# First stage of a two-block transformer kernel: modulation by column-tiled matmuls, squares added in pairs, ctx behind x

## What was changed

The modulation is no longer computed by VectorE. The host lays the first 2048 columns of w_ada out as eight tiles, one for each width tile k, with 128 shift and 128 scale columns each (`w_ada_first`, 1 MB a tile). TensorE multiplies each by a stationary of 32 columns (`cond_pad`, two of them the conditions), in four column tiles at a time: output partitions 32j to 32j + 31 sum width tiles j and j + 4. VectorE copies the row out, two small matmuls with `pick` add the four parts and turn them into columns, and VectorE adds the bias. This runs two tiles ahead of the products of tile k. Squares of x are added in pairs by VectorE, so that four matmuls sum them instead of eight. x arrives in four DMAs ahead of the modulation weights; the ctx tile, its norm and its split come behind x. The product order is staggered (`stage`): unit s begins at tile s and catches up; the fifth group is the decay. The decay matmuls of ctx move behind unit 5 of `pe_qkv`. The norm and the scale are one VectorE instruction, the shift is added in ScalarE's rounding, and GpSimd no longer multiplies x. Small computations for later layers move to the end of `dve_qkv`; several semaphores are merged.

```diff
-            sp.dma_start(cond[:, :, :], dram["conditions"].unsqueeze(0).broadcast_to([P, 2, D])).then_inc(S["small_in"], 16)
+            sp.dma_start(cond_col[:, :, :], dram["cond_cols"]).then_inc(S["small_in"], 16)
+            for i in range(4):
+                sp.dma_start(x_all[:, 2 * i:2 * i + 2, 0:T], dram["x"][:, 2 * i:2 * i + 2, :]).then_inc(S[f"x_in{i}"], 16)
             sp.dma_start(vec[:, :], dram["vectors"]).then_inc(S["vec_in"], 16)
 
-            def ada(a):
-                if a >= 4:
-                    sp.wait_ge(S["ada1_used"], a - 3)
-                sp.dma_start(ada1_w[a % 4][:, :], dram["w_ada"][a // 2 + KC * (a % 2)]).then_inc(S[f"ada_full{a % 4}"], 16)
-
-            for a in (0, 1):
-                ada(a)
-            sp.dma_start(x_all[:, :, 0:T], dram["x"]).then_inc(S["x_in"], 16)
-            ada(2)
-            sp.dma_start(x_all[:, :, T:TC], dram["ctx"]).then_inc(S["ctx_in"], 16)
-            for a in (3, 4, 5):
-                ada(a)
+            def ada(k):
+                if k >= 4:
+                    sp.wait_ge(S["ada1_used"], k - 3)
+                sp.dma_start(ada1_w[k % 4][:, :, :], dram["w_ada_first"][k]).then_inc(S[f"ada_full{k % 4}"], 16)
+
+            for s in range(4):
+                sp_unit(sp, s, 0, dram["w_qkv"][0, s])
+                ada(s)
             sp.dma_start(dd_raw[:, :], dram["w_decay"]).then_inc(S["dd_in"], 16)
+            for k in range(4, KC):
+                ada(k)
+            sp.dma_start(x_all[:, :, T:TC], dram["ctx"]).then_inc(S["x_in0"], 16)
             sp.wait_ge(S["const_step"], 1)
+            sp.wait_ge(S["dd_hi"], 1)
             for d in range(2):
                 sp.dma_start(w_up[16 * d:16 * d + 16, d, :, :], dram["w_dec_up"][d]).then_inc(S["dd_in"], 16)
-            for s in range(4):
-                sp_unit(sp, s, 0, dram["w_qkv"][0, s])
-                if s == 1:
-                    for a in (6, 7):
-                        ada(a)
-            for a in range(8, 16):
-                ada(a)
             for q in range(1, 4):
                 for s in range(4):
                     sp_unit(sp, s, q, dram["w_qkv"][q, s])
...
-        def pool_normalise(pool):
-
+        def pool_first(pool):
+
+            for s in range(4):
+                pool_lo(pool, s, 0)
             pool.wait_ge(S["dd_hi"], 1)
             pool.tensor_tensor(dd_lo[:, :], dd_raw[:, :], dd_hi[:, :].bitcast(F32), ALU.subtract).then_inc(S["dd_split"], 1)
-            for s in range(2):
-                pool_lo(pool, s, 0)
-            pool.wait_ge(S["norm_rstd"], 2)
-            for k in range(KC):
-                pool.tensor_tensor(x_all[:, k, :], x_all[:, k, :], rstd0[:, :], ALU.mult).then_inc(S["x_normed"], 1)
-                if k in (0, 1):
-                    pool_lo(pool, k + 2, 0)
...
-            for i, (ready, out, cols) in enumerate((("norm_sq", ps[:, 4, :], slice(0, T)),
-                                                    ("ctx_sq", ps[:, 5, 0:CTX], slice(T, TC)))):
-                for k in range(KC):
-                    pe.wait_ge(S[ready], k + 1)
-                    pe.matmul(out, ones[:, :], sq0[k % 2][:, cols], start=(k == 0), stop=(k == KC - 1))\
-                      .then_inc(S["sq0_mm"], 1)
-
-
-            pe.wait_ge(S["dd_split"], 1)
-            for k in range(KC):
+            def mod_sums(k):
+
+                pe.wait_ge(S[f"ada_full{k % 4}"], 16 * (k // 4 + 1))
+                if k == 0:
+                    pe.wait_ge(S["cond_ready"], 1)
+                if k == 1:
+                    pe.wait_ge(S["norm_rstd"], 1)
+                if k >= 2:
+                    pe.wait_ge(S["mod_row"], k - 1)
+                for t in range(2):
+                    for j in range(4):
+                        rows = slice(32 * j, 32 * j + 32)
+                        mm = pe.matmul(ps[rows, 5 - k % 2, 0:2 * P], cond_pad[:, j + 4 * t, :], ada1_w[k % 4][:, j + 4 * t, :],
+                                       start=(t == 0), stop=(t == 1), skip_group_check=True)
+                mm.then_inc(S["ada1_used"], 1)
+
+            def mod_turn(k):
+
+                pe.wait_ge(S["mod_row"], k + 1)
+                if k:
+                    pe.wait_ge(S["mod1_ready"], 2 * k - 1)
+                for n in range(2):
+                    mm = pe.matmul(ps[:, 7, 4 * k + 2 * n:4 * k + 2 * n + 2], mod_row[k % 2][:, n * P:(n + 1) * P], pick[:, :],
+                                   start=True, stop=True, skip_group_check=True)
+                mm.then_inc(S["mod_turned"], 1)
+
+            begun = set()
+
+            def pair(s, k):
+
                 pe.wait_ge(S["h_lo"], k + 1)
+                if s < 4:
+                    if s not in begun:
+                        pe.wait_ge(lo_done[s], 1)
+                    mm = products(pe, ps[:, s, :], s, k, h1_hi[:, k, :], h1_lo[:, k, :], s not in begun, k == KC - 1)
+                    if k == KC - 1:
+                        mm.then_inc(unit_done[s], 1)
+                else:
+                    if s not in begun:
+                        pe.wait_ge(S["dd_split"], 1)
+                    decays(ps[:, 6, :], k, h1_hi, h1_lo, s not in begun)
+                begun.add(s)
+
+            def decays(out, k, hi, lo, first):
+
                 wl, wh = dd_lo[:, k * P:(k + 1) * P], dd_hi[:, k * P:(k + 1) * P]
-                for out, hi, lo in ((ps[:, 6, :], h1_hi, h1_lo), (ps[:, 7, 0:CTX], hc_hi, hc_lo)):
-                    pe.matmul(out, wl, hi[:, k, :], start=(k == 0), stop=False)
-                    pe.matmul(out, wh, lo[:, k, :], start=False, stop=False)
-                    mm = pe.matmul(out, wh, hi[:, k, :], start=False, stop=(k == KC - 1))
+                pe.matmul(out, wl, hi[:, k, :], start=first, stop=False)
+                pe.matmul(out, wh, lo[:, k, :], start=False, stop=False)
+                mm = pe.matmul(out, wh, hi[:, k, :], start=False, stop=(k == KC - 1))
                 if k == KC - 1:
                     mm.then_inc(S["dd_mm"], 1)
-                for s in range(4):
-                    pe.wait_ge(lo_done[s], 1)
-                    mm = products(pe, ps[:, s, :], s, k, h1_hi[:, k, :], h1_lo[:, k, :], k == 0, k == KC - 1)
-                    if k == KC - 1:
-                        mm.then_inc(unit_done[s], 1)
+
+            def stage(k):
+
+                if k > 4:
+                    return [(s, k) for s in range(5)]
+                return [(s, k) for s in range(k)] + [(k, i) for i in range(k + 1)]
+
+            def pairs(some):
+                for s, k in some:
+                    pair(s, k)
+
+            for i in range(4):
+                pe.wait_ge(S["norm_pair"], i + 1)
+                pe.matmul(ps[:, 4, :], ones[:, :], sq0[2 * i][:, :], start=(i == 0), stop=(i == 3)).then_inc(S["sq0_mm"], 1)
+                if i == 2:
+                    mod_sums(0)
+            for k in (0, 1):
+                mod_turn(k)
+                mod_sums(k + 1)
+            for k in range(KC - 2):
+                work = stage(k)
+                if k:
+                    mod_sums(k + 2)
+                if k == 0:
+                    mod_turn(2)
+                    pairs(work)
+                else:
+                    pairs(work[:1])
+                    mod_turn(k + 2)
+                    pairs(work[1:])
+            pe.wait_ge(S["mod_row"], KC - 1)
+            for k in range(KC):
+                pe.wait_ge(S["ctx_sq"], k + 1)
+                pe.matmul(ps[:, 5, 0:CTX], ones[:, :], sqc[k % 6][:, :], start=(k == 0), stop=(k == KC - 1))\
+                  .then_inc(S["sq0_mm"], 1)
+            pairs(stage(6))
+            pairs(stage(7))
+
+        def pe_decay_ctx(pe):
+            pe.wait_ge(S["mod1_ready"], 2 * KC)
+            for k in range(KC):
+                wl, wh = dd_lo[:, k * P:(k + 1) * P], dd_hi[:, k * P:(k + 1) * P]
+                pe.matmul(ps[:, 7, 0:CTX], wl, hc_hi[:, k, :], start=(k == 0), stop=False)
...
-                pe.wait_ge(*((S["qkv_ctx_read"], u - 4) if u >= 6 else (S["qkv_lat_read"], u)))
+                pe.wait_ge(*((S["qkv_ctx_read"], u - 5 if u < 8 else u - 4) if u >= 6 else (S["qkv_lat_read"], u)))
                 for k in range(KC):
+                    if u == 4:
+                        pe.wait_ge(S["split_lo"], k + 1)
...
+                if u == 5:
+                    pe_decay_ctx(pe)
...
-            act.wait_ge(S["dve_step"], 3)
-            act.activation(lb_t[:, :], lb_t[:, :], ACT.Exp).then_inc(S["cond_ready"], 1)
             act.wait_ge(S["small_in"], 16)
-            act.activation(cond[:, :, :], cond[:, :, :], ACT.Silu).then_inc(S["cond_ready"], 1)
-            for i, (loaded, squared, cols) in enumerate((("x_in", "norm_sq", slice(0, T)), ("ctx_in", "ctx_sq", slice(T, TC)))):
-                act.wait_ge(S[loaded], 16)
-                for k in range(KC):
-                    if k >= 2:
-                        act.wait_ge(S["sq0_mm"], KC * i + k - 1)
```

(213 more changed lines are left out.)

56 lines of the change are left out of this document (21 added, 35 removed).

## The program it belongs to

```python
def modulate(h, shift, scale):
    return h * (1.0 + scale[:, None, :]) + shift[:, None, :]
...
mod_lat = jnp.split(jax.nn.silu(c) @ w_ada[l] + b_ada[l], 6, axis=-1)
mod_ctx = jnp.split(jax.nn.silu(c_ctx)[None, :] @ w_ada[l] + b_ada[l], 6, axis=-1)
sh1, sc1, gt1, sh2, sc2, gt2 = mod_lat
sh1c, sc1c, gt1c, sh2c, sc2c, gt2c = mod_ctx
pl = project(modulate(rmsnorm(x, g_mix[l]), sh1, sc1), w_in[l], w_dec_up[l], b_dec[l])
pc = project(modulate(rmsnorm(ctx, g_mix[l]), sh1c, sc1c), w_in[l], w_dec_up[l], b_dec[l])
...
# project: z = h @ w_in, split into q, k, v, g, dd (decay), and five more
```

## Where the time went without the edit

| | before |
|---|---|
| device time, median of 3 runs | 2335.5 us (2333.1 to 2338.34) |
| the profiled execution's own time | 2337.77 us |
| its span | 2336.1 us |
| PE busy, share of the span | 2211.3 us, 95% |
| DVE busy | 1056.3 us, 45% |
| ACT busy | 868.9 us, 37% |
| POOL busy | 915.0 us, 39% |
| PE busy from 0 to 100 us | 54.1 us |

### Profiler output for the unedited kernel

How to read it: one execution, slowest core, us unless ns; L and a number is a source line. 1 busy time by engine, 2 the same in 40 slices (tenths; PEclk the granted TensorE clock), 3 DMA queues, 4 the chain that set the end, 5 groups by cost and what they waited for, 6 DMA issues and landing times.

```text
span 2336.1 us, 28554 instructions
## 1 busy us (share of the span) xinstructions
PE 2211.3 (95%) x10196; PEld 1785.3 (76%) x10196; DVE 1056.3 (45%) x1421; ACT 868.9 (37%) x1296; POOL 915.0 (39%) x445
## 2 busy tenths in 40 slices
PE   3899999989998999999999999998999989999997
PEld 1787767668886888887757888886888877888886
DVE  7413566664444222223965333203578766333201
ACT  5313534552323222334244332223555544233222
POOL 5322133234445444443714444443333214444442
PEclk8999999999998999999999999999999999999999
DMA  6312121116552222233213322232221112222232
GB/s 237 110 62 71 38 72 63 46 57 237 177 204 81 99 99 95 78 95 105 72 37 108 99 99 90 81 99 90 73 73 54 54 36 92 99 97 99 78 95 70
DMA packets 64701, 217.33 MB, mean 93 GB/s; under 512 B 7008, under 2 KB 8160, under 8 KB 64384
## 3 DMA queue, kind: packets, MB, share of 16 engines
q1 hardware_dynamic: 64640, 216.52, 28.2%
HBM read 214.40 MB, written 2.10 MB: 93 GB/s over the span
## 4 chain that ended last, share of the span: by engine, by line
PE 66%; DVE 8%; ACT 4%; issue 3%; DVEq 0%; ACTq 0%
PE ps L473 20%; PE ps L475 20%; PE ps L474 20%; DVE hs L1845 1%; DVE acc L1608 1%; PE ps L767 1%; DVE hx L1809 1%; PE ps L864 1%; ACT L937 1%; DVE h_lo L1571 1%; DVE hd L1792 1%; DVE r_lo L1832 1%; DVE hlf L1818 0%; ACT h_hi L1128 0%; PE ps L858 0%
## 5 line engine op out<-in xcount | busy, mean ns | idle before, releaser
L361 POOL TENSOR_TENSOR w_lo<-w_raw,w_hi 128x1024 fp32r<-128x1024 f32 (+2 forms) x376 | 860.5, 2297 | 1367.1 <-ACT w_hi L929 1366.8
L473 PE MATMUL ps<-h_hi,w_lo 128*128 128x512 f32 x1920 | 757.4, 394 | 17.8 <-DVE h_lo L1571 5.6
L475 PE MATMUL ps<-h_hi,w_hi 128*128 128x512 f32 x1920 | 750.8, 391 | 0.0
L474 PE MATMUL ps<-h_lo,w_hi 128*128 128x512 f32 x1920 | 750.8, 391 | 0.0
L929 ACT ACTIVATE w_hi<-w_raw 128x1024 fp32r<-128x1024 f32 (+2 forms) x376 | 370.9, 995 | 509.9 <-PE ps L475 507.1
L473 PEld LDWEIGHTS ps<-h_hi,w_lo 128*128 128x128 f32 x1920 | 363.3, 189 | 101.8 <-DVE h_lo L1571 6.9
L475 PEld LDWEIGHTS ps<-h_hi,w_hi 128*128 128x128 f32 x1920 | 362.6, 189 | 76.5
L474 PEld LDWEIGHTS ps<-h_lo,w_hi 128*128 128x128 f32 x1920 | 363.0, 189 | 75.4 <-issue 1.3
L473 PE MATMUL ps<-gu_hi,w_lo 128*128 128x512 f32 x528 | 205.4, 389 | 0.0
L474 PE MATMUL ps<-gu_lo,w_hi 128*128 128x512 f32 x528 | 205.4, 389 | 0.0
L475 PE MATMUL ps<-gu_hi,w_hi 128*128 128x512 f32 x528 | 205.4, 389 | 0.0
(11 more groups left out here) (330 smaller groups left out, 2523.1 us busy)
## 6 DMA issues: line engine op xcount, KB each, us to landing
w_raw<-in_w_ffn_in SPq DMA_DIRECT2D x132, 512.0 KB, 3.2
ada_w<-in_w_ada SPq DMA_DIRECT2D x48, 512.0 KB, 4.7
w_raw<-in_w_hg SPq DMA_DIRECT2D x40, 512.0 KB, 3.2
w_raw<-in_w_ffn_out SPq DMA_DIRECT2D x48, 384.0 KB, 3.1
w_raw<-in_w_conv_gate SPq DMA_DIRECT2D x32, 512.0 KB, 3.2
w_raw<-in_w_merge SPq DMA_DIRECT2D x32, 512.0 KB, 4.9
w_raw<-in_w_ffn_out SPq DMA_DIRECT2D x48, 320.0 KB, 2.9
w_raw<-in_w_cp SPq DMA_DIRECT2D x20, 512.0 KB, 3.4
```

What stands on the lines that cost most here:

```text
L361: pool.tensor_tensor(w_lo[s][:, 0:n], raw[s][:, 0:n], w_hi[s][:, 0:n].bitcast(F32), ALU.subtract).then_inc(lo_done[s], 1)
L473: pe.matmul(out, wl, hi, start=first, stop=False)
L474: pe.matmul(out, wh, lo, start=False, stop=False)
L475: return pe.matmul(out, wh, hi, start=False, stop=last)
```

## Timing with the edit

About level: a run takes 0.26% less time than it did.

| | before | after |
|---|---|---|
| device time, median | 2337.64 us (12 runs) | 2332.2 us (12 runs) |
| lowest to highest | 2333.1 to 2340.35 us | 2329.16 to 2334.09 us |
| span of the profiled execution | 2336.1 us | 2332.1 us |
| last matmul of the first stage ends | 92.4 us | 79.6 us |
| first matmul of unit 4 (the next unit) | 94.45 us | 86.13 us |

The ratio of after to before is 0.9974, with a 95% interval of 0.9966 to 0.9983: the change is faster by 5.4 us, where 18 were forecast. The two profiled executions are 4.0 us apart (2336.1 and 2332.1 us).

A forecast was written before the change was run, and what follows sets the result against it. TensorE's path was taken to bound the first stage: 25.5, 27.6, 6, 3.4 and 1 us make 63.5; the pause gives 71.5, ctx decay 74.5 against 94.5. Less 2 us for clock, 18 us gained: 2317 us, between 2309 and 2328.

The forecast's parts named there:

- The first product at 25.5 us: First stage: the first tile is ready at about 25.5 us, after modulation, value, rounding and low half.
- Gaps of 1 us in the stage: First stage, after the first tile is ready: gaps in TensorE's path take 1 us.
- 120 products in 27.6 us: First stage on TensorE: 120 matmuls of the five groups, 0.23 us apart, take 27.6 us.
- 2 us for a slower clock: Allowance taken off the gain for a slower clock: 2 us, leaving 18 us gained.
- Modulation by column matmuls at 6 us for five tiles: First stage: five remaining modulation tiles on TensorE cost 17 us without overlap, 4.3 if four run together; 6 taken.
- The pause behind the stage, about 8 us: ScalarE's ctx split ahead of the q copies: next unit starts about 8 us after the stage's end, at 71.5 us.
- VectorE's modulation products, 48.2 us, hold up each tile: First 95 us before the change: VectorE's modulation products take 48.2 us and each tile's last matmuls wait for them.
- Sum of the stage: First stage after the change: first tile, products, modulation tiles, ctx sums and gaps end near 63.5 us.
- the ctx sums: First stage on TensorE: the ctx sums take 3.4 us.
- the ctx decay matmuls taking 2.8 instead of 3 us: The ctx decay matmuls, moved behind the ctx split, return 3 us of the gain.

## Looking back

### Why the prediction was wrong in its size

The direction was forecast rightly; the gain was 5.4 us where 18 us were forecast, and the time of 2332.2 us lies above the range that ended at 2328 us.

**Main cause of the measured outcome.** The first stage ended 12.9 us earlier (79.6 instead of 92.4 us), because VectorE no longer computes the modulation and GpSimd no longer works beside it; 2.8 of the 12.9 us are only the ctx decay matmuls that moved out, and what the changed order of products and the squares added in pairs gave was not tried by itself. Of the 12.9 us, 9.2 us were given back: 4.6 us by a longer pause behind the stage, 1.8 us by matmuls at half clock behind that pause, 2.8 us by the ctx decay matmuls that moved out of the stage. That leaves 3.7 us at the last copy of v. And the stage was 16 us longer than forecast; 9.3 of these went when one copy in VectorE's order, for which TensorE waited in tiles 2 to 5, was put behind the low half. Two edits of order alone, with no work taken away, brought the kernel from 2332.2 us (ratio to before 0.9974) to 2317.76 us (ratio 0.993, 16.0 us under the kernel before on the same chip), about what was forecast for the change.

**The first product at 25.5 us: right.** Measured was 26.02 us.

**Gaps of 1 us in the stage: the step that failed.** The forecast gave 1 us to all waits of TensorE behind the first product. TensorE waited 7.1 us from tile 1 to tile 5 (1.2, 2.3, 1.2, 1.2 and 1.2 us). The forecast asked when each operation's inputs are there and not in which order the engine takes its operations. VectorE copies the modulation row of tile k + 2 before it makes the low half of tile k; TensorE computes that row only after the products of tile k - 1, so each engine stands while the other works. With the low half moved ahead of the copy the waits of tiles 2 to 5 were gone, the stage ended 9.3 us earlier, and the kernel took 2324.89 us (ratio 0.9943).

**120 products in 27.6 us: the other part of the miss.** They took 37.0 us with the small turning matmuls between them (those that turn the modulation row into columns), which the sum left out. The first 27 took 12.1 us, and 13.5 us with the turning matmuls, where 6.1 were due at 0.227 us each: most were 0.43 us apart, at a granted clock of 0.58 to 0.72 between 20 and 50 us. These are means over the engine's two levels, 1.2 and 2.4 GHz. Before the clock fell at 22 us, TensorE had run short groups of matmuls with waits of 0.5 to 0.6 us between them. When these waits were filled with further matmuls, the granted clock was 1.00 from 20 to 40 us, and the stage ended 4.0 us earlier despite them. The forecast set 2 us for a slower clock in all; here it cost about 6 us in these products and 1.8 us behind the stage. The Trainium skill ("TensorE: Matmul & The Clock Gate", "Part 1: The HAM clock gate") says that the slower level is the default and that activity lifts it. The second half agrees with the 1.00 that the filled waits brought; the first is not seen in this column, which has 1.00 from 0 to 20 us, also ahead of the first matmul.

**Modulation by column matmuls at 6 us for five tiles: right.** Measured were 6.2 us: 1.94 us for the first of the five, while the granted clock was 0.50, and 1.07 us for each of the others. Eight 256-column fp32 matmuls into the full width, the sums of the ctx squares, took 3.6 us in the same trace at a granted clock of 1.00, so eight in four column tiles ran 3.4 times as fast. The Trainium skill ("TensorE: Matmul & The Clock Gate", "Part 3: Packing small matmuls") gives 2.38 times for three column tiles; no run here had three.

**The pause behind the stage, about 8 us: right in mechanism.** ScalarE rounds the eight ctx tiles ahead of the q copies and the next high halves, so the next unit waits. The pause was 6.57 us. With the q copies and high halves put between ScalarE's roundings of ctx, the pause fell to 1.37 us and the kernel took 2324.94 us (ratio 0.995).

**VectorE's modulation products, 48.2 us, hold up each tile: half right.** They came late, but about 10 of those 48.2 us came from GpSimd's work beside them: six of the 32 products took 2.6 to 3.4 us instead of 1.22, four of them beside GpSimd's norm. With only the norm moved from GpSimd to VectorE, and the modulation left as it was, these four took 1.2 us each, and the kernel took 2332.4 us, as little as the whole change. The Trainium skill ("SBUF — State Buffer", "Summary: rules for kernel authors") says that where VectorE has two SBUF inputs and GpSimd's operation reads SBUF, the second to issue blocks until the first finishes; the product's two durations agree with that. The forecast read the total of the group and not its two sizes of duration.

Sum of the stage: forecast 63.5 us, measured 79.6. The first product was 0.5 us later, the waits 6.1 us longer, the products with their turns 9.4 us longer, the column matmuls and the ctx sums as forecast within 0.2 us: 16 us together. With the pause 1.4 us shorter than forecast, the ctx decay matmuls taking 2.8 instead of 3 us and the clock behind the pause taking 1.8 instead of 2 us, the 18 us forecast become the 3.7 us at the last copy of v. The other 1.7 of the measured 5.4 us come from later in the kernel or from the spread between executions; which was not tried.

### What to carry to other kernels

When work is moved to another engine, write down the order of every engine around the hand-over: an operation that waits for a later step of another engine must not stand ahead of one that this engine needs next. Here two such orders held 14.8 us back at the last copy of v, about 10 us in the ratio of the whole time, and mending them took no work away and added none. Before an engine is relieved, look whether its operations have two durations; the neighbour that makes them long may be the cheaper one to move. Short waits scattered through the stage cost twice here, once as waits and once in TensorE's clock behind them.

### What the runs showed of the hardware that was not expected

The clock in the attention stage, which no edit touched, differed between the profiled executions of two kernels. The table of stretches for the 25 us from the last copy of v, first with the low half ahead, then with the q copies ahead:

```profile
188.10:213.10 25.00, 23.96 (x89) 18.72 (x90) 16.01 (x22) 13.10 (x17) 8.08 (x4) 0.86 0.19 64
```

```profile
191.90:216.90 25.00, 24.02 (x106) 19.38 (x107) 17.75 (x22) 13.44 (x18) 9.38 (x4) 1.00 0.22 72
```

TensorE was busy 24 us in both and had waited the same 1.66 us at the start, but did 89 matmuls at a granted clock of 0.86 in one and 106 at 1.00 in the other. From the last copy of v to the last decay matmul of that stage (the one at 441.42 and 440.32 us) the two took 253.3 and 248.4 us, and the kernel after took 251.6. So single spans of kernels that differ only in the first stage are apart by up to 5 us for this reason, and the shift at the last copy of v is the cleaner measure of the change. The other executions point the same way: all four runs of the kernel with the low half ahead had a mean clock of 0.982 over their whole span, the four with the q copies ahead 0.983 to 0.985. What decides the clock there was not tried.
